# Splitting the gate units of layer 0, moving a table to GpSimd, and blank products before three norms' turns

### What is the reference?

```python
for i in range(DEPTH):
    z = x @ w_in[i]
    q, k, v, u, g_attn, g_ssm = jnp.split(z, splits, axis=-1)
    a_out = sliding_window_attention(q, k, v, attn_sinks[i], rel_bias)
    s_out = s5_mixer(u, ...)          # complex diagonal scan, gelu, GLU
    merged = (jax.nn.sigmoid(g_attn) * (a_out @ w_branch_attn[i])
              + jax.nn.sigmoid(g_ssm) * (s_out @ w_branch_ssm[i]))
    x = layer_norm(DEEPNORM_ALPHA * x + merged @ w_out[i], ln1_g[i], ln1_b[i])
    ffn = swiglu(x, ...) if i % 2 == 0 else moe_swiglu(x, ...)
    ple = jax.nn.sigmoid(x @ ple_w_gate[i]) * (p[i] @ ple_w_proj[i])
    x = layer_norm(DEEPNORM_ALPHA * x + ffn + ple, ln2_g[i], ln2_b[i])
```

### What was edited?

The first split unit of layer 0 becomes unit 5 instead of 9, so that the gate units 5 to 8 are split too, with a table of its own for the places of their high parts. The rotation table of the scan (`make_turns`) is made by GpSimd instead of VectorE. The second unit's load is issued ahead of the small loads, the bias rows move from units 1 and 2 to units 2 and 3 on TensorE and from the input groups to the query groups on ScalarE, and the values are copied before the keys. VectorE's list is reordered. Before each turned block of the norms 0 to 2 TensorE makes three products of the identity with constants, which nobody reads.

```diff
--- before.py
+++ after.py
@@ -42,7 +42,7 @@
 FSTEPS = DFF // 256
 ESTEPS = DFE // 512
 MIXER_UNITS = 22
-FIRST_SPLIT = 9
+FIRST_SPLIT = 5
 PLAIN_UNITS = FIRST_SPLIT
 MIXER_RING = 4
 RING_ORDER = (2, 3, 0, 5, 1, 4)
@@ -59,9 +59,11 @@
 LATE_HI = {12: "ring4", 13: "ring5", 14: "late", 15: "ring4", 16: "ring5", 17: "norm", 18: "ring4", 19: "late", 20: "ring5", 21: "ring4"}
 EARLY_HI = {i: ("ring4", "ring5", "early")[i % 3] for i in range(11)} | {11: "turns"}
 ROUNDS = ((0, range(8)), (1, range(4)), (1, range(4, 8)))
-HI_PLACE = ({i: p for i, p in (EARLY_HI | LATE_HI).items() if i >= FIRST_SPLIT}, EARLY_HI | LATE_HI)
+GATE_HI = {5: "ring4", 6: "ring5", 7: "early", 8: "ring4", 9: "ring5", 10: "ring4", 11: "turns"}
+HI_PLACE = (GATE_HI | LATE_HI, EARLY_HI | LATE_HI)
 EARLY = 4
 WARM = 6
+AWAKE = 3
 GELU_C = 0.7978845608028654
 BIAS_W = 3 * P
 
@@ -648,11 +650,10 @@
                     if u:
                         load(u, src, ring_slot(u))
                     u += 1
-                    if u == 1:
+                    if u == 2:
                         sp.dma_start(raw.rearrange("p a b c -> p (a b c)"), bc_in[0]).then_inc(raw_dma, 16)
                         sp.dma_start(relb_sb[0:BUCKETS + 1], relb).then_inc(table_dma, 16)
                         sp.dma_start(hot_sb[0:BUCKETS + 1], hot_in).then_inc(table_dma, 16)
-                    if u == 2:
                         small_loads()
                     if u == RING:
                         skew_bias()
@@ -837,8 +838,8 @@
                         for k in range(KD):
                             if u == 0 and t == 0 and k == KD // 2:
                                 pe.wait_ge(xT_rest, 16)
-                            if u in (1, 2) and k % 4 == 2:
-                                bias_row_of(4 * (u - 1) + 2 * t + k // 4)
+                            if u in (2, 3) and k % 4 == 2:
+                                bias_row_of(4 * (u - 2) + 2 * t + k // 4)
                             if split:
                                 mm = product_by_column(dst, (xTh if l else x0h)[:, k, :], xIl[:, k, :], u, KD, k, t * P, k == 0, k == KD - 1)
                             else:
@@ -940,7 +941,7 @@
                     project("q")
                     turn_maps(0)
                     project("kv")
-                    turn_values(), local_products(0), input_states(0), scores(0)
+                    local_products(0), turn_values(), input_states(0), scores(0)
                     project("g")
                     input_states(1)
                 else:
@@ -1039,8 +1040,15 @@
                     mm.then_inc(unit_used, 1)
                 u += 4
 
+                def stay_awake(n, b, times):
+
+                    pe.wait_ge(var_ready, NB * n + b + 1)
+                    for _ in range(times):
+                        pe.matmul(bank[OUT_BANKS[2 * b]][:, 0:SEQ], ident, cst[:, 0:SEQ], start=True, stop=True)
+
                 def turn(src, b):
 
+                    stay_awake(1 if src is xa else 2 * l, b, AWAKE)
                     pe.wait_ge(ln_ready, b + 1 + (NB if src is xa else 2 * NB * l))
                     for q in range(2):
                         ps = bank[OUT_BANKS[2 * b + q]]
@@ -1382,22 +1390,27 @@
                     if g == 0:
                         act.wait_ge(*((shifted_zeroed, 2), (zeroed, 3))[l])
                     shift_inputs(lambda d, s: act.activation(d, s, ACT.Copy), g, (0, 1) if l else range(4), shifted_ready[0])
-                    if l == 0:
-                        copy_rows(g)
+                    if l == 0 and g == 0:
+                        act.wait_ge(xT_dma, 16)
+                        act.wait_ge(xT_rest, 16)
+                        act.activation(x0h[:], xT[:], ACT.Copy).then_inc(x0_hi, 1)
                 for g in (2, 3):
                     src = group(g)
                     act.activation(qT[:, 2 * (g - 2):2 * (g - 1), :], src, ACT.Copy, scale=HD ** -0.5).then_inc(qk_ready, 1)
                     act.wait_ge(qk_ready, 4 * l + g - 1)
                     act.nop().then_inc(g_free[g % 2], 1)
+                    if l == 0:
+                        copy_rows(g - 2)
+                        if g == 3:
+                            act.wait_ge(turns_ready, 1)
                     early_hi(3 + g)
                 if l == 0:
                     copy_maps(0)
-                    act.activation(x0h[:], xT[:], ACT.Copy).then_inc(x0_hi, 1)
+                act.activation(vt.rearrange("p a b -> p (a b)"), group(4)[:, 1, :], ACT.Copy).then_inc(v_ready, 1)
                 for kv in range(2):
                     for q in (0, HD):
                         ins = act.activation(kT[q:q + HD, kv, :], group(4)[kv * HD:(kv + 1) * HD, 0, :], ACT.Copy)
                 ins.then_inc(qk_ready, 1)
-                act.activation(vt.rearrange("p a b -> p (a b)"), group(4)[:, 1, :], ACT.Copy).then_inc(v_ready, 1)
                 act.wait_ge(qk_ready, 4 * l + 3)
                 act.wait_ge(v_ready, l + 1)
                 act.nop().then_inc(g_free[0], 1)
@@ -1678,6 +1691,9 @@
             pool.wait_ge(decay_arg, 1)
             exp_accurate(pool, c.link, sm(RR), sm(RR), sm(NR), sm(NI), sm(DEN)).then_inc(decay_ready, 1)
             pool.wait_ge(decay_ready, 1)
+            pool.wait_ge(powers_ready, 1)
+            make_turns(pool, c.link, (ring[:, 5, 0:256], ring[:, 5, 256:512]), 0)
+            pool.nop().then_inc(turns_ready, 1)
             for l in range(DEPTH):
                 for g in range(2) if l else ():
                     pool.wait_ge(u_ready, 2 * l + g + 1)
@@ -1878,7 +1894,6 @@
                     dve.wait_ge(zeroed, 2)
                     dve.wait_ge(warmed, 1)
                     output_maps(dve, link, 0, [v[:, n:n + 256] for v in (scratch_a, scratch_b) for n in (0, 256)])
-                    make_turns(dve, link, (scratch_a[:, 0:256], scratch_b[:, 0:256]), 0)
                 else:
                     early_lo(1), early_lo(2), early_lo(3), early_lo(4)
 
@@ -1886,8 +1901,7 @@
 
                     n = 2 * l + b
                     if b == 0:
-                        if l:
-                            dve.wait_ge(turns_ready, l)
+                        dve.wait_ge(turns_ready, l + 1)
                         dve.wait_ge(local_full, 2 * l + 1)
                     co, si = (turns[:, i, 8 * b:8 * b + 8, :].rearrange("p a m -> p (a m)") for i in range(2))
                     re, im = bank[2][:, :], bank[3][:, :]
@@ -1999,12 +2013,12 @@
 
                 if l == 0:
                     temps = (prod[:, 0, :], prod[:, 1, :])
-                    output_powers(dve, link, 0, (scratch_a[:, 0:512], scratch_b[:, 0:512]), 8, (0,))
+                    output_powers(dve, link, 0, (scratch_a[:, 0:512], scratch_b[:, 0:512]), 8, (0, 8))
                     dve.wait_ge(x0_hi, 1)
                     dve.tensor_tensor(xIl[:], xT[:], x0h[:].bitcast(F32), ALU.subtract).then_inc(x0_lo, 1)
-                    scan_states(0), logits(0)
-                    normalise(0), scan_states(1)
-                    output_powers(dve, link, 0, temps, 8, (8,))
+                    early_lo(5), early_lo(6)
+                    scan_states(0), logits(0), early_lo(7)
+                    normalise(0), scan_states(1, 8)
                 else:
                     scan_states(0), early_lo(5), logits(0), early_lo(6), normalise(0), early_lo(7), scan_states(1, 8)
                 attended_lo(0), early_lo(9), logits(1), gelu_in_half(0), normalise(1), early_lo(10)
@@ -2014,14 +2028,9 @@
                 gelu_half(1), early_lo(12)
                 dve.wait_ge(gelu_ready, 2 * (l + 1))
                 gelu_lo(0), gelu_lo(1), attended_lo(1), logits(2), early_lo(13), normalise(2)
-                if l == 1:
-                    early_lo(14), gated(0), gated(1), early_lo(15)
-                else:
-                    gated(0), gated(1), early_lo(14)
+                early_lo(14), gated(0), gated(1), early_lo(15)
                 dve.wait_ge(s_ready, 2 * (l + 1))
                 gated_lo(0), gated_lo(1)
-                if l == 0:
-                    early_lo(15)
                 attended_lo(2), early_lo(16)
 
 
```

### What did one profiled run look like?

One profiled execution on the slowest core, in us unless ns is written; L12 is line 12 of the kernel. 1 busy time (PEld: TensorE's weight loads), 2 busy tenths in 40 slices (PEclk: granted clock), 3 DMA queues, 4 the chain that ended last, 5 costly groups with the idle time before them and its releaser, 6 DMA issues.

```text
span 1607.3 us, 24068 instructions
## 1 busy us (share of the span) xinstructions
PE 1570.6 (98%) x9028; PEld 1332.7 (83%) x9028; DVE 1354.6 (84%) x1300; ACT 999.9 (62%) x913; POOL 149.8 (9%) x157
## 2 busy tenths in 40 slices
PE   8999999999999999999999999999999999999996
PEld 6889799999899978888888888888888888888884
DVE  8797856655687788999998999998999998999998
ACT  7345444334546437776777777777677677767763
POOL 2000139940300000000000000000000000000000
PEclk9999999999999999999999999999999999999998
DMA  7535855554444568999999999999999999999993
GB/s 225 162 107 183 301 180 192 185 183 132 130 132 148 200 230 297 360 372 359 361 369 334 351 369 370 352 366 334 351 371 360 354 377 332 345 377 364 360 361 124
DMA packets 169448, 456.55 MB, mean 284 GB/s; under 512 B 7638, under 2 KB 60919, under 8 KB 168872
## 3 DMA queue, kind: packets, MB, share of 16 engines
q1 hardware_dynamic: 168472, 450.87, 78.1%
q0 software_dynamic: 768, 4.75, 0.8%
q10 hardware_dynamic: 144, 0.05, 0.0%
HBM read 453.02 MB, written 2.62 MB: 283 GB/s over the span
## 4 chain that ended last, share of the span: by engine, by line
PE 86%; DVE 8%; issue 3%; DMA 1%; ACT 1%; SPq 0%; DVEq 0%; ACTq 0%
PE psum L735 20%; PE psum L737 20%; PE psum L736 20%; PE psum L742 6%; PE psum L744 6%; PE psum L743 6%; PE psum L845 4%; DVE wl L466 2%; PE psum L1199 1%; PE psum L871 1%; ACT wh L460 1%; PE psum L802 1%; DMA ring<-in_w_pg 1%; DVE hid L2190 1%; DMA ring<-in_w_in 1%
## 5 line engine op out<-in xcount | busy, mean ns | idle before, releaser
L466 DVE TENSOR_TENSOR wl<-ring,wh 128x2048 fp32r<-128x2048 f32 x269 | 609.3, 2287 | 67.0 <-ACT wh L460 63.2
L460 ACT ACTIVATE wh<-ring 128x2048 fp32r<-128x2048 f32 x307 | 581.7, 1920 | 126.3 <-PE psum L737 78.4
L736 PE MATMUL psum<-wl,xgh 128*128 128x512 f32 x896 | 349.2, 390 | 0.0
L735 PE MATMUL psum<-wh,xgh 128*128 128x512 f32 x704 | 282.0, 401 | 1.0 <-DVE xgl L2174 0.5
L737 PE MATMUL psum<-wh,xgl 128*128 128x512 f32 x704 | 274.9, 390 | 0.0
L736 PEld LDWEIGHTS psum<-wl,xgh 128*128 128x128 f32 x896 | 168.5, 188 | 32.4
L735 PE MATMUL psum<-wh,hidh 128*128 128x512 f32 x440 | 172.7, 393 | 3.7 <-DVE wl L466 2.8
L736 PE MATMUL psum<-wl,hidh 128*128 128x512 f32 x448 | 174.4, 389 | 0.0
L737 PE MATMUL psum<-wh,hidl 128*128 128x512 f32 x440 | 171.4, 390 | 0.0
L466 DVE TENSOR_TENSOR wl<-ring,wh_spare 128x2048 fp32r<-128x2048 f32 x72 | 164.5, 2284 | 3.0 <-ACT wh_spare L460 3.0
L735 PEld LDWEIGHTS psum<-wh,xgh 128*128 128x128 f32 x704 | 132.2, 188 | 33.6 <-DVE wl L466 5.5
(11 more groups left out here) (435 smaller groups left out, 2769.5 us busy)
## 6 DMA issues: line engine op xcount, KB each, us to landing
ring<-in_moe_gu SPq DMA_DIRECT2D x224, 1024.0 KB, 7.2
ring<-in_moe_dn SPq DMA_DIRECT2D x112, 1024.0 KB, 7.3
ring<-in_w_in SPq DMA_DIRECT2D x25, 1024.0 KB, 5.4
ring<-in_w_gu SPq DMA_DIRECT2D x22, 1024.0 KB, 5.1
ring<-in_w_dn SPq DMA_DIRECT2D x11, 1024.0 KB, 4.9
ring<-in_w_out SPq DMA_DIRECT2D x8, 1024.0 KB, 6.2
ring<-in_w_pg SPq DMA_DIRECT2D x8, 1024.0 KB, 5.2
ring<-in_w_ba SPq DMA_DIRECT2D x4, 1024.0 KB, 5.1
```

Of the source, the lines that this page charges most:

```text
L460: eng.activation(parts(u)[0], ring[:, ring_slot(u), :], ACT.Copy).then_inc(hi_ready, 1)
L466: eng.tensor_tensor(lo, ring[:, ring_slot(u), :], hi.bitcast(F32), ALU.subtract).then_inc(lo_ready, 1)
L735: pe.matmul(dst, ah, bh, start=first, stop=False, skip_group_check=True)
L736: pe.matmul(dst, ah, bl, start=False, stop=False, skip_group_check=True)
```

### What were the times without the change?

| | |
|---|---|
| median of three runs | 1609.08 us (1606.87 to 1609.2) |
| profiled execution: its own time, its span | 1609.16 us, 1607.3 us |
| busy TensorE, VectorE, ScalarE, GpSimd | 98%, 84%, 62%, 9% of the span |
| chain that ended last | PE 86%, DVE 8%, issue 3%, DMA 1%, ACT 1% |
| TensorE's wait for the second unit's DMA | 2.09 us, ended at 16.33 us |
| first branch product of layer 0 (first use of unit 15) | starts at 139.97 us, after 0.72 us of waiting for `ring_split` |
| TensorE's waits for VectorE's norm, four (`xb`) and one (`xa`) | 6.2 us and 1.3 us |

### Did it help?

Run time went up by 1.5%.

| | before | after |
|---|---|---|
| median | 1608.38 us (1606.87 to 1609.2) | 1631.71 us (1629.58 to 1633.41) |
| ratio | | 1.0146, 95% interval 1.0128 to 1.0163 |
| profiled execution: its own time, its span | 1609.16 us, 1607.3 us | 1633.41 us, 1631.6 us |
| mean granted clock | 0.995 | 0.988 |

The account below looks back on a forecast made before the run. TensorE was taken to bound the stretch, with other engines expected to end last. From 1609.1 us, 6 lost (5 to the first branch product, about 1 clock) less 1.7 at the norms gave 1613.4; predicted 1613, 8 in 10 between 1605 and 1619.

Parts of the forecast that it names:

- the second half of the sum: After layer 0's scan starts: first branch product 5 us later, about 1 us for the clock, norms 1.7 us back.
- the scan of layer 0 starts no earlier: Layer 0's front: hidden waits bring no earlier scan, as TensorE waits about 3 us in unit 3, 2.5 before the map turns.
- two hidden waits: TensorE, layer 0's front: 2.13 us before the value turn and 2.09 us for the second unit's DMA would be hidden.
- The split gate units: TensorE, layer 0: a split unit takes 5.7 us against 7.07 plain; four newly split save about 5 us.
- The mechanism for unit 10: Its high part shares unit 8's buffer; ScalarE waits before the first attended copy, holding VectorE's low part of unit 9; unsized.
- For unit 12: Its high part waits for unit 10 in front of the second tanh of GELU on ScalarE; no separate size.
- The third mechanism: Unit 15's low part precedes the gated values' low parts, its high part follows ScalarE's scaling: 1.27 + 1.9 + 2.28 + 1.3 us.
- The blank products: TensorE before norm turns: the clock held gives 1.5 us each at norms 0 and 2; norm 1 costs about 1.3 us.
- a clock that falls in the idle time of the late mixer: Layer 0's late mixer: TensorE idles there and the clock may fall, costing about 1 us more.
- The strongest rival: ScalarE and VectorE keep up behind shorter units, most of 9 us stays, ending near 1601 us; chance of faster 0.18.

### Why was the prediction wrong?

The forecast was slower, 1613 us with a range of 1605 to 1619; measured were 1631.7. The direction and the second half of the sum held; one term, the start of the scan in layer 0, was put at no change and is 20.4 us.

**Main cause: the load of the seventh weight unit (unit 6) is issued 12.8 us later, and ScalarE now waits for it in front of the copies on which the scan depends.** The bias rows are eight rows of the attention bias, which TensorE makes, ScalarE copies and SyncE writes out. Their move makes ScalarE finish them at 51.1 us instead of 38.3. SyncE's queue holds the two transfers of the bias table in front of unit 6's load and waits for all eight rows, so that this load goes out at 57.19 us instead of 44.39 and lands near 66 us. When unit 6 was plain, TensorE first used it at 76.5 us, so such a load would still have been in time (argued from these rows; no run shows it). But the change splits it, and its high part, the copy that ScalarE makes of a split unit, stands in ScalarE's list ahead of the copies of the turned maps: ScalarE waits 14.88 us for the load, and TensorE 13.73 us for ScalarE. With only this load issued ahead of the bias transfers the kernel took 1617.3 us, and the scan started 17.05 us earlier. With only the bias rows put back it took 1621.1 us, scan 13.2 us earlier. With both it took 1613.4 us, and the scan started at 62.85 us, 1.6 us before that of the old kernel.

With the load and the bias rows both left late, the 20.4 us can be added up from the traces. TensorE's waits of 1.98 and 2.53 us for the bias rows and of 13.73 us for the map copies are 18.2 us. Products that ran longer add 6.4 us: the weight products with the last four bias rows took 12.37 us (35.21 to 47.58) instead of 9.13, and the turns of the maps 6.86 us instead of 3.69. The granted clock was down to 0.50 there; with both edits, at a clock of 1.00, the turns took 4.03 us. Two old waits that are gone, 2.09 and 2.13 us, take 4.2 us off.

**The step that failed** was "the scan of layer 0 starts no earlier", which the sum carried as no change. It set two hidden waits (2.13 and 2.09 us) against TensorE's new waits for the bias rows, put at 3 and 2.5 us; these were right in kind and measured 1.98 and 2.53 us. What the step left out was SyncE's queue, which cost the wait of 13.73 us. The bias rows were followed to TensorE, which needs their banks, and not to the engine that sends them to memory and whose next entry is a weight load. The page before doesn't show that load as a wait, since nobody waited for it; the timeline of SyncE's queue does, with a transfer at 38.33 us, the next at 43.99 and the load at 44.39. The Trainium skill ("DMA: Bandwidth & Descriptors", in "Anatomy of one DMA — SWDGE (gpsimd) path") says that a semaphore wait of a DMA "happens on the issuing sequencer before dispatch". The section is on GpSimd's path and the queue here is SyncE's; its rows agree, with nothing issued between 51.12 and 56.79 us while the first transfer is waited for.

**The split gate units.** A plain unit took 7.07 us and the first newly split one 5.85 us (85.72 to 91.57 us after), where 5.7 was forecast; four of them are about 5 us of TensorE's work. None of it is seen in the time. The wait for the second unit's DMA (2.09 us) and that before the value turn (2.13 us) are gone, as said.

**ScalarE's high parts in front of short copies.** The prediction put the first product with the branch weights of layer 0 5 us later; between scan and branch the measured loss is 5.1 us (75.5 us before, 80.6 after). The mechanism for unit 10 was the one named: its high part shares a buffer with unit 8, waits 7.78 us for TensorE, and holds the first attended copy; moved behind that copy it gave 3.25 us of the stretch back. For unit 12 it was right in kind: moved behind GELU's second tanh it gave another 1.6 us. The third mechanism, the reordered low parts around the gated values, was almost nothing: from ScalarE's scaling of the gated values to the first branch product it is 6.66 us (158.77 to 165.43), as the prediction's chain of 6.75 us has it, but it was 6.37 us before too (133.60 to 139.97). So some 4.8 of the 5.1 us were lost ahead of it, in TensorE's waits of 2.20 us behind unit 6 (for VectorE's softmax), 2.76 us in front of unit 9 and 2.44 us for the gates' buffer in the GLU, and in a clock that fell behind the last of them, less what the shorter units saved. The wait behind unit 6 the prediction had not named, nor that for the gates' buffer, though unit 12's high part accounts for 1.4 us of it.

**The blank products.** Forecast were 1.5 us back at each of the norms 0 and 2 and 1.3 us lost at norm 1, 1.7 us net. In the changed kernel the distances between fixed points give 1.57 back, 1.15 lost and 1.00 back, 1.4 net; alone on the old kernel the trace gives 1.58, 1.15 and 0.92 and the time 0.9987 of before, with an interval up to 1.0003, so that the traces carry this reading and the times only don't contradict it.

**The sum, as it came out:** 20.4 at the front, 5.3 from scan to norm, 1.4 back at the norms, 24.3 us by the traces at the last expert's products; the medians differ by 23.3 us. The prediction allowed about 1 us for a clock that falls in the idle time of the late mixer. It did: behind the wait for the gates' buffer the granted clock was 0.67 from 152 to 156 us, and 16 products stood 0.21 us apart instead of 0.12, about 1.5 us. The larger fall, which it had not foreseen, was at the front, to 0.50 to 0.87 in most windows from 36 to 72 us. The strongest rival, that ScalarE and VectorE keep up, most of 9 us stays and the time falls to 1601 us, did not come true even with the lists mended. With the bias rows back, the load first and the high parts of units 10 and 12 moved, the kernel took 0.9974 of the old time (0.9964 to 0.9985). Its trace is 0.4 us ahead of the old one at the first turn of norm 0 and 2.0 us at the last expert's product. So of the 2.0 us that this trace shows 1.6 came from the norms, and next to nothing from the split units and the hidden waits.

### What carries over to other kernels?

When work moves later on one engine, follow its result to every reader, the queue that issues the transfers among them: what stands behind the wait in that queue is delayed too, even if today nobody waits for it. When a unit gets a new preparation step on another engine, look at what its input's arrival now blocks in that engine's list; a step that waits for a transfer or for a buffer of a busy engine belongs behind the short copies that others wait for. And a filler in front of an instruction pays only where that instruction waits anyway: here the same products gave 0.9 to 1.6 us at two norms and cost 1.15 us at the one whose first turn waited for nothing.

### What did the runs show of the hardware?

**Beside GpSimd's table many of VectorE's operations took twice as long, and some of GpSimd's too.** `TENSOR_TENSOR` on 128x256 with two inputs in SBUF took 0.42 us before and 0.83 us after in four instructions from 36.9 to 40.1 us, when GpSimd was busy 3.89 of 4 us; the one just ahead of them, at 36.59 us, still took 0.41. The same operation in VectorE's timeline, before and after:

```profile
34.49 0.42 DVE L561 TENSOR_TENSOR arena<-xb 128x256 f32<-128x256 f32 x1
```

```profile
39.30 0.83 DVE L563 TENSOR_TENSOR arena<-xb 128x256 f32<-128x256 f32 x1
```

The table itself took GpSimd 26.4 us (18.46 to 44.86), where VectorE had needed 11.1. So the move took 11 us from VectorE's list and gave some 7 back in slower work beside it: the four copies ahead of the place where the table stood ended at 44.3 us instead of 36.9. In the changed kernel VectorE had time to spare (it waited 14.63 us in front of the scan); with the load first and the bias rows back it had none. The slowing goes the other way too: from 22.93 to 28.78 us GpSimd's operations on 128x64 took 0.90 to 1.03 us each beside VectorE's on 128x768, which took 0.96 to 1.05 us (0.95 to 0.96 before), while GpSimd's on 128x128 from 29.82 to 30.95 us took 0.40. The Trainium skill ("SBUF — State Buffer", "Terms") says of the port pair that the two engines share that it is held for the whole instruction and that the loser blocks; the longer times on both sides agree, though no run of the changed kernel took GpSimd's work away to show it by itself.

**A short wait lowered the clock in one place and not in another.** After a wait of 1.98 us for a bias row, with TensorE busy 4.00 of 4 us before it, the granted clock was 0.66 and then 0.50 in two windows in which TensorE was busy throughout (windows of the changed kernel: stretch, its length, busy time of TensorE, its weight loads, VectorE, ScalarE and GpSimd, granted clock, DMA share, GB/s):

```profile
28.00:32.00 4.00, 4.00 (x16) 2.42 (x15) 3.58 (x9) 3.90 (x9) 3.79 (x7) 1.00 0.08 29
32.00:36.00 4.00, 2.02 (x8) 1.04 (x6) 3.76 (x8) 3.82 (x9) 3.85 (x6) 1.00 0.00 0
36.00:40.00 4.00, 4.00 (x11) 2.17 (x10) 3.93 (x7) 2.22 (x2) 3.89 (x6) 0.66 0.00 0
40.00:44.00 4.00, 4.00 (x10) 2.65 (x9) 3.83 (x7) 0.00 (x0) 3.84 (x6) 0.50 0.00 0
```

From the product that waited, of the fifth bias row, to the last stretch of that weight unit it is 12.4 us (35.21 to 47.58); before it was 9.1 us (28.44 to 37.57). The old kernel's wait of 2.13 us at 58 us left the clock at 1.00 from 56 to 60 us. With the bias rows back in units 1 and 2 and the load first, the clock was 1.00 in all windows from 28 to 60 us, with GpSimd as busy as in the changed kernel and a wait of 1.86 us before 47.73 us; with the load alone moved, a wait of 2.2 us stood before the same bias row and the clock fell to 0.61. So the wait at this place, not GpSimd, goes with the fall. Later, waits of 2.76 us at 124 us and of 2.44 us at 153 us in the changed kernel left the clock at 1.00 and took it to 0.67. What tells these waits apart no run here shows.
